# Whole-row shuffle stores, and x stored and loaded by pairs of rows, in a two-layer decoder step

## Chip, cores and metric

The kernel runs on all eight cores of one Trainium2 chip, every core with one prompt sequence and 16 sample tokens of its own and with the same weights; the cores exchange nothing. The metric is device time in microseconds (us) of the slowest core.

## What is computed

Two layers, each an RMSNorm, a mixer with two branches, and a gated feed-forward network with a short causal convolution. The reference, cut to the core of a layer:

```python
h = rmsnorm(x, norm1_g[l])
proj = h @ w_in[l]                      # u_pool | u_ssm | gate logits pool | gate logits ssm
y_pool, hp = pool_mixer(u_pool, ...)    # windows 2/4/8/16, minus the token, then 128 -> 256 per group
y_s, hr, hi = ssm_mixer(u_ssm, ...)     # 32 groups of 16 channels, 64 complex states, scan; + D * u
y_ssm = glu_out(y_s, w_glu[l])          # gelu, then a gated product
x = x + (gate_pool * y_pool + gate_ssm * y_ssm) @ w_out[l]
h2 = rmsnorm(x, norm2_g[l])
f, hc = conv_ffn(h2, st_conv[l], w_up[l], conv_w[l], conv_b[l], w_down[l])
x = x + f                               # after both layers: y = rmsnorm(x, norm_f_g)
```

A core has 2048 + 16 prompt positions, 16 sample tokens, a model width of 1024 and a feed-forward width of 2816. Shapes in the trace: x is 8 row tiles (m) of 128 channels; the feed-forward width is 22 tiles (j).

## The kernel before

**Units.** The 2064 prompt positions are cut into three blocks of 688; the third carries the 16 sample tokens as well. A unit u is block u % 3 of layer u // 3, so there are six, 0 to 5; units 2 and 5 hold a third block ("last"). The feed-forward network of unit u and the mixer of unit u + 1 are interleaved. In TensorE's order (`pe_order`, written out by hand) one round is: the head of mixer u + 1 (the product with w_in for u, L651); 22 up tiles of unit u (L771 and L776), with four pieces of the state-space input product between them (L669, which reads U8, after up tiles 0, 3, 7 and 11) and four of its output product (L689 to L691, after up tiles 17 to 20); the down projection (L793); then the tail of mixer u + 1 (`tail`: gates L709, GLU L718, pool branch L726, output L740). Three PSUM buffers go round for all large products.

**The shuffles.** The state-space branch works on chunks of 8 positions, so u and y pass through DRAM to change their layout: channels on the partitions on one side, 16 channels x 8 positions on the other. A unit has 86 chunks (`CH`), a last unit 102 (`CB`, one for each sample more). `shuffle_u` stores four tiles of usT into scr1 (L448) and loads U8 from it (L453); `shuffle_y` stores four tiles of Y8 into scr2 (L463) and loads ysT (L467). In the trace both scratch tensors are called scr. All four tiles are laid out for 102 chunks, also where 86 are used. VectorE's `y_skip` adds D * u to ysT when it has landed, ScalarE's `y_gelu` makes gy from that, which the GLU products read. VectorE's `pool` uses memory that Y8 lies in, so it waits until all four tiles are in scr2.

**Who orders what.** Each engine has a program of its own, in the order written. SP issues all shuffles and all moves of x, GpSimd all weight loads (f32 in DRAM, bf16 in SBUF), into a ring of four tiles `wr`. In VectorE's order the down projection's accumulators are emptied by `x_down(u, m)`: m = 0 and 1, then `y_skip` of all four tiles, then m = 2 to 7 with the pool branch between them.

**x.** Two buffers X hold the x of two units. At the end of a unit SP stores the eight row tiles (to scrx in the first layer, L527; to the result y_allT in the second, after the final norm, L530), waits for all of them, and loads the x of unit u + 2 into the same buffer (`load_x`, L474; from x_tT for layer 0, from scrx for layer 1). The norm of that next x is computed in the tail before it: ScalarE squares six row tiles after m = 5 of its tail, VectorE two, and both wait for all eight loads; behind ScalarE's squares in its order stand the tanh of the gates of m = 6 (L945), which free the gates' PSUM buffers.

```python
e.wait_ge(s_xs[u % 2], 128 * (u // 2 + 1))          # SP: all eight stores of the unit, then load_x(u + 2)
...
e.wait_ge(s_x[u % 2], 128 * (u // 2 + 1))           # ScalarE, square("n1", u, 0): all eight loads
```

## Time and profile before

| what | value |
|---|---|
| two timed runs | 2222.04 and 2326.96 us, median 2274.5 us |
| the profiled execution: its own time | 2188.27 us |
| its span (slowest core, core 7) | 2186.4 us; the eight cores 2147.1 to 2186.4 us |
| TensorE busy, mean granted clock on core 7 | 79% of the span, 0.902 |
| VectorE, ScalarE busy | 52%, 28% |
| DMA packets | 166561, of these 104912 under 512 bytes |
| SP's hardware queue | 116736 packets, 67.24 MB |
| GpSimd's software queue (weights) | 49680 packets, 167.53 MB |

The span runs from the first to the last instruction of the slowest core. A share of busy time is a mean over stages with different limits, so the places that matter are looked up one by one: which wait of TensorE ends last there, and what ended it. A DMA's time is from its issue to its landing and holds the time it queues behind others.

### The profile page before, as it was taken

The page shows a single profiled execution, that of the slowest core. Times are in us where ns is not written, and L with a number is a line of the kernel's source. Part 1 is how long each engine was busy: PE and PEld are TensorE (multiplying, and loading weights), DVE is VectorE, ACT ScalarE, POOL GpSimd, SP SyncE. Part 2 cuts the span into 40 slices and gives each one's busy share as a digit, 9 for nine tenths or more (in the row PEclk, how much of TensorE's full clock was granted, in tenths as well). Part 3 has the DMA queues.
Part 4 walks back from the last instruction along what each step waited for, and adds up shares of the span by engine and source line. Part 5 has one row for each costly group of instructions (what it writes and reads, how often), then busy time and mean ns, then how long its engine had stood idle before and what let it go on. Part 6 is the DMA issues. An engine that isn't in the chain of part 4 may idle for free.

```text
span 2186.4 us, 31092 instructions; the slowest of 8 cores (2147.1 to 2186.4 us)
## 1 busy us (share of the span) xinstructions
PE 1731.0 (79%) x11680; PEld 1101.3 (50%) x11680; DVE 1133.2 (52%) x1539; ACT 619.2 (28%) x784; POOL 182.8 (8%) x349
## 2 busy tenths in 40 slices
PE   1422259799799988979799689698969988998976
PEld 1211136466466655645455456465646655664644
DVE  7265155385346782535682445482545872555622
ACT  2625023233123322123231133232223321323311
POOL 0000000001010101100001010011100101100100
PEclk9665579899899999989999899899989999998988
DMA  7150824967885759977859986659766759674694
GB/s 161 61 65 0 118 45 82 95 113 90 147 174 103 127 88 106 210 166 82 109 97 116 102 165 80 103 103 109 119 155 113 117 83 116 110 146 78 107 71 101
DMA packets 166561, 236.76 MB, mean 108 GB/s; under 512 B 104912, under 2 KB 107216, under 8 KB 165584
## 3 DMA queue, kind: packets, MB, share of 16 engines
q0 software_dynamic: 49680, 167.53, 53.2%
q1 hardware_dynamic: 116736, 67.24, 15.9%
q8 instruction: 97, 1.59, 0.3%
q14 instruction: 48, 0.39, 0.1%
HBM read 370.53 MB, written 33.00 MB: 185 GB/s over the span
## 4 chain that ended last, share of the span: by engine, by line
PE 47%; DMA 27%; DVE 14%; issue 5%; ACT 4%; SPq 2%; DVEq 0%; ACTq 0%; POOLq 0%
PE pm L771 11%; DMA scr<-Y 11%; PE pm L776 9%; PE pm L709 7%; PE pm L793 5%; PE pm L740 5%; DMA U<-scr 4%; PE pm L718 3%; DMA scrx<-X 3%; DMA wr<-down_tiles 2%; DMA ysT<-scr 2%; PE pm L651 2%; DVE T L1025 2%; DMA X<-scrx 2%; DVE cb L1028 2%
## 5 line engine op out<-in xcount | busy, mean ns | idle before, releaser
L793 PE MATMUL pm<-a_ff,wr 128*128 128x344 bf16 (+1 forms) x2112 | 337.1, 324 | 74.0 <-DMA wr<-down_tiles 53.0
L771 PE MATMUL pm<-h,wr 128*128 128x346 bf16 (+1 forms) x2112 | 350.0, 318 | 23.8 <-DVE a_ff L1025 14.1
L1028 DVE SCALAR_TENSOR_TENSOR cb<-pm,vecs,cb 128x688 f32<-128x688 f32 (+1 forms) x264 | 247.7, 938 | 194.1 <-ACT cb L992 134.1
L776 PE MATMUL pm<-h,wr 128*128 128x344 bf16 (+1 forms) x2112 | 335.1, 310 | 0.0
L793 PEld LDWEIGHTS pm<-a_ff,wr 128*128 128x128 bf16 x2112 | 213.8, 102 | 196.3 <-issue 79.5
L709 PE MATMUL pm<-h,wr 128*128 128x344 bf16 (+1 forms) x1536 | 249.1, 317 | 44.1 <-ACT tz L945 44.1
L771 PEld LDWEIGHTS pm<-h,wr 128*128 128x128 bf16 x2112 | 203.5, 99 | 147.1 <-issue 36.4
L776 PEld LDWEIGHTS pm<-h,wr 128*128 128x128 bf16 x2112 | 205.7, 97 | 109.3
L709 PEld LDWEIGHTS pm<-h,wr 128*128 128x128 bf16 x1536 | 152.6, 100 | 126.0 <-issue 46.3
L1008 ACT ACTIVATE cb<-cb 128x688 f32<-128x688 f32 (+1 forms) x132 | 103.3, 783 | 336.1 <-DVE cb L1028 336.0
L992 ACT ACTIVATE cb<-pm,vecs 128x688 f32<-128x688 f32 (+1 forms) x132 | 122.8, 931 | 192.1 <-PE pm L771 189.6
L718 PE MATMUL pm<-gy,wG 128*128 128x344 bf16 (+1 forms) x768 | 125.2, 313 | 58.3 <-ACT gy L924 55.6
L1025 DVE TENSOR_TENSOR a_ff<-cb,pm 128x688 bf16<-128x688 f32 (+1 forms) x132 | 115.4, 875 | 88.3 <-ACT cb L1008 66.0
L561 POOL DMA_DIRECT2D wr<-up_tiles x132 | 69.8, 529 | 672.1 <-PE pm L776 556.5
L718 PEld LDWEIGHTS pm<-gy,wG 128*128 128x128 bf16 x768 | 74.8, 98 | 99.0 <-issue 61.7
L651 PE MATMUL pm<-h,wr 128*128 128x344 bf16 (+1 forms) x768 | 120.5, 316 | 5.1 <-DVE h L1028 4.3
L1028 DVE SCALAR_TENSOR_TENSOR h<-X,vecs,rstd 128x688 bf16<-128x688 f32 (+1 forms) x96 | 85.5, 934 | 68.9 <-ACT rstd L873 68.9
L740 PE MATMUL pm<-mg,wr 128*128 128x344 bf16 (+1 forms) x768 | 114.8, 310 | 6.7 <-DVE mg L1028 6.7
L1025 DVE TENSOR_TENSOR X<-X,pm 128x688 f32<-128x688 f32 (+1 forms) x48 | 42.1, 876 | 142.8 <-PE pm L793 139.9
L859 ACT ACTIVATE sq<-X 128x688 bf16<-128x688 f32 (+1 forms) x90 | 66.6, 777 | 167.3 <-DVE X L1025 68.3
L651 PEld LDWEIGHTS pm<-h,wr 128*128 128x128 bf16 x768 | 75.0, 99 | 49.2 <-issue 11.7
L1028 DVE SCALAR_TENSOR_TENSOR tp<-tp,pm 128x688 f32<-128x688 f32 (+1 forms) x48 | 42.0, 876 | 110.0 <-ACT tp L945 110.0
(171 smaller groups left out, 1519.2 us busy)
## 6 DMA issues: line engine op xcount, KB each, us to landing
wr<-up_tiles POOLq DMA_DIRECT2D x132, 512.0 KB, 5.9
wr<-down_tiles POOLq DMA_DIRECT2D x66, 512.0 KB, 14.4
wr<-gate_tiles POOLq DMA_DIRECT2D x48, 512.0 KB, 8.9
wr<-u_tiles POOLq DMA_DIRECT2D x24, 512.0 KB, 5.9
wG<-glu_tiles POOLq DMA_DIRECT2D x48, 256.0 KB, 13.1
wr<-out_tiles POOLq DMA_DIRECT2D x24, 512.0 KB, 5.3
...
```

What stands on the lines that cost most here:

```text
L561: e.dma_start(out=wr[i % NRING][:], in_=w_dram[kind][lay(u), k]).then_inc(s_w[i % NRING], 16)
L651: ins = e.matmul(pt[:, hi, 0:n], lhsT=wt[:, k, (c % 2) * 128:(c % 2) * 128 + 128], rhs=h1[:, k, hi * n:hi * n + n], start=k == 0, stop=k = ...
L709: ins = e.matmul(pt[:, hi, 0:n], lhsT=gt[:, k, c:c + 128], rhs=h1[:, k, hi * n:hi * n + n], start=k == 0, stop=k == KT - 1)
L718: ins = e.matmul(pt[:, hi, 0:n], lhsT=zt[:, k, c:c + 128], rhs=gy[:, k, hi * n:hi * n + n], start=k == 0, stop=k == 3)
L740: ins = e.matmul(pt[:, hi, 0:n], lhsT=wt[:, k, (m % 2) * 128:(m % 2) * 128 + 128], rhs=mg[:, k, hi * n:hi * n + n], start=k == 0, stop=k = ...
L771: ins = e.matmul(p_g[:, hi, 0:n + 2], lhsT=wt[:, k, 0:128], rhs=h2[:, k, hi * n:hi * n + n + 2], start=k == 0, stop=k == KT - 1)
L776: ins = e.matmul(p_v[:, hi, 0:n], lhsT=wt[:, k, 128:256], rhs=h2[:, k, 2 + hi * n:2 + hi * n + n], start=k == 0, stop=k == KT - 1)
L793: ins = e.matmul(pt[:, hi, 0:n], lhsT=wt[:, f % 16, :], rhs=a_ff[:, k, hi * n:hi * n + n], start=k == 0, stop=k == FT - 1)
L992: e.activation(out=two(cb_, n), in_=p_g[:, :, 0:n], func=AF.Identity, scale=V(V_CW + l * 3 * FT + j), bias=V(V_CB + l * FT + j)).then_inc( ...
L1008: e.activation(out=cb_[:, 0:2 * n], in_=cb_[:, 0:2 * n], func=AF.Gelu_apprx_tanh).then_inc(s_gc, 1)
L1025: return e.tensor_tensor(out=out, in0=a, in1=c, op=op)
L1028: return e.scalar_tensor_tensor(out=out, in0=a, scalar=s, in1=c, op0=op0, op1=op1)
```

## The change

Both scratch tensors exist twice, for 86 and for 102 chunks, and usT, ysT and Y8 are packed to the chunk count of the unit (views `usT(t, cb)`, `ysT(t, cb)`, `Y8(i, cb)` of one flat row for each partition). A store of usT then moves one run of 8 x 86 elements for each partition. The layout of scr2 is turned round: it now holds Y8's rows as they are, and the regrouping is done by the load of ysT, which becomes eight DMAs of 16 partitions each. For x, each semaphore of stores and of loads becomes four, one for each pair of row tiles. SP's waits for stores move into `load_x`, ahead of each pair's two loads; ScalarE waits for the loads pair by pair, VectorE for the last pair.

```diff
-    scr1 = nc.dram_tensor("scr1", [512, 8, CB], BF16, kind="Internal").ap()
-    scr2 = nc.dram_tensor("scr2", [512, 8, CB], BF16, kind="Internal").ap()
+    scr1 = [nc.dram_tensor("scr1_%d" % c, [512, 8, c], BF16, kind="Internal").ap() for c in (CH, CB)]
+    scr2 = [nc.dram_tensor("scr2_%d" % c, [512, 8, c], BF16, kind="Internal").ap() for c in (CH, CB)]
...
+    def rows8(t, i, cb):
+        return t[:, i, 0:8 * cb].rearrange("p (s c) -> p s c", s=8)
...
-                    e.dma_start(out=scr1[t * 128:(t + 1) * 128, :, 0:cb], in_=usT[:, t, :, 0:cb]).then_inc(s_scr1[t], 16)
+                    e.dma_start(out=scr1[is_last(v)][t * 128:(t + 1) * 128], in_=usT(t, cb)).then_inc(s_scr1[t], 16)
...
-                                in_=scr1[(t - 1) * 128:t * 128].rearrange("(g q) s c -> (q s) g c", q=16)[:, :, 0:cb]).then_inc(s_u8[t - 1], 16)
+                                in_=scr1[is_last(v)][(t - 1) * 128:t * 128].rearrange("(g q) s c -> (q s) g c", q=16)).then_inc(s_u8[t - 1], 16)
...
-                        e.wait_ge(s_ysl[i], 16 * v)
-                    e.dma_start(out=scr2[i * 128:(i + 1) * 128].rearrange("(g q) j c -> (q j) g c", q=16)[:, :, 0:cb],
-                                in_=Y8[:, 8 * i:8 * i + 8, 0:cb]).then_inc(s_scr2[i], 16)
+                        e.wait_ge(s_ysl[i], 128 * v)
+                    e.dma_start(out=scr2[is_last(v)][i * 128:(i + 1) * 128], in_=Y8(i, cb)).then_inc(s_scr2[i], 16)
                 if i > 0:
                     e.wait_ge(s_scr2[i - 1], 16 * (v + 1))
-                    e.dma_start(out=ysT[:, i - 1, :, 0:cb], in_=scr2[(i - 1) * 128:i * 128, :, 0:cb]).then_inc(s_ysl[i - 1], 16)
+                    src = scr2[is_last(v)][(i - 1) * 128:i * 128].rearrange("(q j) g c -> g q j c", j=8)
+                    for g in range(8):
+                        e.dma_start(out=ysT(i - 1, cb)[16 * g:16 * g + 16], in_=src[g]).then_inc(s_ysl[i - 1], 16)
...
             for m in range(KT):
+                if v >= 2 and m % 2 == 0:
+                    e.wait_ge(s_xs[v % 2][m // 2], 32 * (v // 2))
+                    if lay(v) == 1:
+                        e.wait_ge(s_xs[b % 2][m // 2], 32 * (b // 2 + 1))
...
-                e.dma_start(out=X[v % 2][:, m, 0:nt], in_=src).then_inc(s_x[v % 2], 16)
+                e.dma_start(out=X[v % 2][:, m, 0:nt], in_=src).then_inc(s_x[v % 2][m // 2], 16)
...
             if u + 2 < NU:
-                e.wait_ge(s_xs[u % 2], 128 * (u // 2 + 1))
-                if lay(u + 2) == 1:
-                    w = blk(u + 2)
-                    e.wait_ge(s_xs[w % 2], 128 * (w // 2 + 1))
                 load_x(u + 2)
...
-                if kind == "n1":
-                    e.wait_ge(s_x[u % 2], 128 * (u // 2 + 1))
...
+            if kind == "n1" and m % 2 == 0:
+                e.wait_ge(s_x[u % 2][m // 2], 32 * (u // 2 + 1))
...
             if kind == "n1" and m == 6:
-                e.wait_ge(s_x[u % 2], 128 * (u // 2 + 1))
+                e.wait_ge(s_x[u % 2][3], 32 * (u // 2 + 1))
```

The rest of the diff writes the same views where ScalarE and VectorE read and write usT, ysT and Y8, and the stores of x into the four semaphores.

Three places show how SP's program changes; a row has the line, the shapes (a DMA's shape is partitions or rows x runs x elements) and the semaphores waited for. First the shuffle of u in unit 1, of before and then of the changed kernel (scr_86 is the scratch tensor for 86 chunks):

```order
L448 DMA scr<-usT 1024x1x86 [waits act_usT,U8_landed0]
L448 DMA scr<-usT 1024x1x86 [waits act_usT,U8_landed1]
L453 DMA U_74<-scr 128x8x86 [waits scr1_stored0,act_gy]
L448 DMA scr<-usT 1024x1x86 [waits act_usT,U8_landed2]
L453 DMA U_74<-scr 128x8x86 [waits scr1_stored1,act_gy]
```

```order
L462 DMA scr_86<-usT 128x688 [waits act_usT,U8_landed0]
L462 DMA scr_86<-usT 128x688 [waits act_usT,U8_landed1]
L467 DMA U_74<-scr_86 128x8x86 [waits scr1_stored0,act_gy]
L462 DMA scr_86<-usT 128x688 [waits act_usT,U8_landed2]
L467 DMA U_74<-scr_86 128x8x86 [waits scr1_stored1,act_gy]
```

The order stands; the stores go from 1024 runs of 86 elements to 128 runs of 688, the loads keep their 1024 runs. In unit 2 the store was a row of 816 elements for each partition before, too.

Second the shuffle of y in unit 1, before and changed:

```order
L463 DMA scr<-Y_87 128x8x86 [waits act_Y8,ysT_landed0]
L463 DMA scr<-Y_87 128x8x86 [waits act_Y8,ysT_landed1]
L467 DMA ysT<-scr 128x8x86 [waits scr2_stored0]
L463 DMA scr<-Y_87 128x8x86 [waits act_Y8,ysT_landed2]
L467 DMA ysT<-scr 128x8x86 [waits scr2_stored1]
```

```order
L477 DMA scr_86<-Y_87 128x688 [waits act_Y8,ysT_landed0]
L477 DMA scr_86<-Y_87 128x688 [waits act_Y8,ysT_landed1]
L482 DMA ysT<-scr_86 16x8x86 [waits scr2_stored0]
L482 DMA ysT<-scr_86 16x8x86 x7
L477 DMA scr_86<-Y_87 128x688 [waits act_Y8,ysT_landed2]
L482 DMA ysT<-scr_86 16x8x86 [waits scr2_stored1]
L482 DMA ysT<-scr_86 16x8x86 x7
```

Each load becomes eight issues ahead of the next store. In the last units a load was one run for each partition, as the row of unit 2 shows, before and changed:

```order
L467 DMA ysT<-scr 128x816 [waits scr2_stored0]
```

```order
L482 DMA ysT<-scr_102 16x8x102 [waits scr2_stored0]
L482 DMA ysT<-scr_102 16x8x102 x7
```

There it goes from 128 runs to 1024. Third the load of unit 3's x at the end of unit 1, before and changed (x1 is the buffer that is stored and loaded, x0 the one whose stores of block 0 the load reads back):

```order
L527 DMA scrx<-X_93 128x688 [waits dve_x_down] x8
L474 DMA X_93<-scrx 128x688 [waits x_stored1,x_stored0]
L474 DMA X_93<-scrx 128x688 x7
```

```order
L546 DMA scrx<-X_93 128x688 [waits dve_x_down] x8
L493 DMA X_93<-scrx 128x688 [waits x1_stored0,x0_stored0]
L493 DMA X_93<-scrx 128x688
L493 DMA X_93<-scrx 128x688 [waits x1_stored1,x0_stored1]
L493 DMA X_93<-scrx 128x688
L493 DMA X_93<-scrx 128x688 [waits x1_stored2,x0_stored2]
L493 DMA X_93<-scrx 128x688
L493 DMA X_93<-scrx 128x688 [waits x1_stored3,x0_stored3]
L493 DMA X_93<-scrx 128x688
```

The eight loads follow the eight stores as before, with four waits among them where one stood ahead.

## Rows read from the trace of the kernel before

**Rows 1.** The page: packets, MB and time of SP's queue; the chain's shares.

```profile
q1 hardware_dynamic: 116736, 67.24, 15.9%
...
PE 47%; DMA 27%; DVE 14%; issue 5%; ACT 4%; SPq 2%; DVEq 0%; ACTq 0%; POOLq 0%
```

**Rows 2.** TensorE's waits: line, what ended them, us in total, times, longest us.

```profile
PE pm L793 <- DMA wr<-down_tiles: 53.0, 13, 8.5
PE pm L709 <- ACT tz L945: 44.1, 7, 17.5
PE pside L669 <- DMA U<-scr: 43.8, 3, 16.6
...
PE pm L793 <- DVE X L1025: 21.0, 4, 9.7
```

**Rows 3.** Timeline of TensorE: start us, us, instructions [idle before, what ended it].

```profile
424.43 0.79 PE L669 MATMUL pside<-U,Bin 128*64 128x86 bf16 x16 [14.55 <-DMA U<-scr]
...
973.38 4.57 PE L709 MATMUL pm<-h,wr 128*128 128x352 bf16 x16 [15.35 <-ACT tz L945]
...
1304.53 4.49 PE L709 MATMUL pm<-h,wr 128*128 128x344 bf16 x16 [6.38 <-ACT tz L945]
...
1634.18 4.74 PE L709 MATMUL pm<-h,wr 128*128 128x344 bf16 x16 [17.53 <-ACT tz L945]
```

**Rows 4.** DMA issues in unit 1's shuffle of u: count, KB, median us to landing.

```profile
scr<-usT SPq DMA_DIRECT2D x4, 172.0 KB, 18.7
```

**Rows 5.** The same in unit 2, 690 to 722 us.

```profile
scr<-usT SPq DMA_DIRECT2D x4, 204.0 KB, 5.5
U<-scr SPq DMA_DIRECT2D x4, 204.0 KB, 5.9
```

**Rows 6.** Stretches behind two waits: length, busy times, PEclk granted, DMA share, GB/s.

```profile
424.50:429.00 4.50, 4.50 (x33) 2.70 (x34) 0.00 (x0) 0.00 (x0) 0.00 (x0) 0.61 1.10 49
...
973.50:978.00 4.50, 4.50 (x18) 2.38 (x17) 0.89 (x1) 0.38 (x1) 0.00 (x0) 0.55 0.01 4
```

**Rows 7.** The chain that ended last: start us, us, what (a DMA to landing).

```profile
387.53 9.35 DMA scr<-usT
...
528.93 2.47 PE pm L771 x16
536.24 2.48 PE pm L771 x16
540.54 44.00 DMA scr<-Y
584.61 2.92 DMA ysT<-scr
...
918.46 33.70 DMA scrx<-X
957.09 11.26 DMA X<-scrx
969.17 3.43 ACT sq L859 x5
...
1250.50 22.31 DMA scrx<-X
...
1604.56 11.67 DMA y_allT<-X
1620.49 8.59 DMA X<-scrx
```

**Rows 8.** Timeline of VectorE in unit 0, the first pool and y_skip.

```profile
277.49 0.89 DVE L1025 TENSOR_TENSOR sc<-upT 128x703 f32<-128x703 bf16 x1 [51.39 <-DMA scr<-Y]
...
293.69 3.47 DVE L1028 SCALAR_TENSOR_TENSOR ysT<-usT,vecs,ysT 128x688 bf16<-128x688 bf16 x4
```

**Rows 9.** Timeline of SP's issues: start us, us of issuing, DMAs.

```profile
263.00 0.58 SPq L467 DMA_DIRECT2D ysT<-scr  x1
...
952.28 5.24 SPq L474 DMA_DIRECT2D X<-scrx  x8
```

More of the change, by code:

```diff
@@ L215, in build_program @@
     upT = A.new("upT", [128, 4, 16 + NTM], BF16)
-    usT = A.new("usT", [128, 4, 8, CB], BF16)
+    usT_ = A.new("usT", [128, 4, 8 * CB], BF16)
     gy, _ = A.at("gy", [128, 4, NTM], BF16, A.off["usT"])
     U8 = A.new("U8", [128, 32, CB], BF16)
-    ysT, _ = A.at("ysT", [128, 4, 8, CB], BF16, A.off["U8"])
+    ysT_, _ = A.at("ysT", [128, 4, 8 * CB], BF16, A.off["U8"])
     X = [A.new("X0", [128, KT, NTM]), None]
@@ L235, in build_program @@
     stcs, _ = A.at("stcs", [128, FT, 16, 2], F32, o_)
-    Y8, o_ = A.at("Y8", [128, 32, CB], BF16, g0_)
+    Y8_, o_ = A.at("Y8", [128, 4, 8 * CB], BF16, g0_)
     hs_t, o_ = A.at("hs_t", [128, 4, 16, 16], F32, o_)
@@ L334, in build_program @@
     s_kb = sem("act_Kb")
-    s_x = [sem("x_landed%d" % i) for i in range(2)]
-    s_xs = [sem("x_stored%d" % i) for i in range(2)]
+    s_x = [[sem("x%d_landed%d" % (i, q)) for q in range(4)] for i in range(2)]
+    s_xs = [[sem("x%d_stored%d" % (i, q)) for q in range(4)] for i in range(2)]
     s_out = sem("out_stored")
@@ L416, in p_free, with usT, ysT, Y8 @@
                 "yp": (s_mz, 16 * u + 2 * i + 1), "z1": (s_mz, 16 * u + 2 * i + 2), "out": (s_xo, 8 * u + i + 1)}[kind]
+    def rows8(t, i, cb):
+        return t[:, i, 0:8 * cb].rearrange("p (s c) -> p s c", s=8)
+    def usT(t, cb):
+        return rows8(usT_, t, cb)
+    def ysT(t, cb):
+        return rows8(ysT_, t, cb)
+    def Y8(i, cb):
+        return rows8(Y8_, i, cb)
     def two(ap, n):
@@ L430, in sp_program @@
         for m in range(KT):
-            e.dma_start(out=X[0][:, m, 0:TBP], in_=x_tT[m * 128:(m + 1) * 128, 0:TBP]).then_inc(s_x[0], 16)
+            e.dma_start(out=X[0][:, m, 0:TBP], in_=x_tT[m * 128:(m + 1) * 128, 0:TBP]).then_inc(s_x[0][m // 2], 16)
         e.dma_start(out=vecs[:], in_=vecs_d).then_inc(s_vec, 16)
@@ L542, in sp_program @@
         for i in range(2):
-            e.wait_ge(s_xs[i], 128 * NU // 2)
+            for q in range(4):
+                e.wait_ge(s_xs[i][q], 32 * NU // 2)
     def pool_program(e):
@@ L883, in u_ssm @@
                 c0 = n // 8
-                e.copy(out=usT[:, t, :, 0:c0], in_=pt[:, 0, 0:n].rearrange("p (c s) -> p s c", s=8))
-                e.copy(out=usT[:, t, :, c0:CH], in_=pt[:, 1, 0:n - NSM].rearrange("p (c s) -> p s c", s=8))
-                e.copy(out=usT[:, t, 0, CH:CB], in_=pt[:, 1, n - NSM:n]).then_inc(s_us, 1)
+                e.copy(out=usT(t, CB)[:, :, 0:c0], in_=pt[:, 0, 0:n].rearrange("p (c s) -> p s c", s=8))
+                e.copy(out=usT(t, CB)[:, :, c0:CH], in_=pt[:, 1, 0:n - NSM].rearrange("p (c s) -> p s c", s=8))
+                e.copy(out=usT(t, CB)[:, 0, CH:CB], in_=pt[:, 1, n - NSM:n]).then_inc(s_us, 1)
             else:
-                e.copy(out=usT[:, t, :, 0:CH].rearrange("p s (a c) -> p s a c", a=2),
+                e.copy(out=usT(t, CH).rearrange("p s (a c) -> p s a c", a=2),
                        in_=pt[:, :, 0:n].rearrange("p a (c s) -> p s a c", s=8)).then_inc(s_us, 1)
@@ L914, in y_out @@
                 e.wait_ge(s_hp, 2 * v + 2)
-            e.copy(out=Y8[:, 8 * i:8 * i + 8, 0:cb].rearrange("p (g a) c -> p a g c", a=2),
+            e.copy(out=Y8(i, cb).rearrange("p (g a) c -> p a g c", a=2),
                    in_=pside[:, :, 0:4 * cb].rearrange("p a (g c) -> p a g c", g=4)).then_inc(s_y8, 1)
@@ L923, in y_gelu @@
                         e.wait_ge(s_scr1[i], 16 * (v + 1))
+                cb = chunks(v)
                 ins = e.activation(out=gy[:, t, 0:TBP].rearrange("p (c s) -> p c s", s=8),
-                                   in_=ysT[:, t, :, 0:CH].rearrange("p s c -> p c s"), func=AF.Gelu_apprx_tanh)
+                                   in_=ysT(t, cb)[:, :, 0:CH].rearrange("p s c -> p c s"), func=AF.Gelu_apprx_tanh)
                 if is_last(v):
-                    ins = e.activation(out=gy[:, t, TBP:TBP + NSM], in_=ysT[:, t, 0, CH:CB], func=AF.Gelu_apprx_tanh)
+                    ins = e.activation(out=gy[:, t, TBP:TBP + NSM], in_=ysT(t, CB)[:, 0, CH:CB], func=AF.Gelu_apprx_tanh)
                 ins.then_inc(s_gy, 1)
@@ L1371, in y_skip @@
             for t in range(4):
-                e.wait_ge(s_ysl[t], 16 * (v + 1))
-                stt(ysT[:, t, :, 0:cb], usT[:, t, :, 0:cb], V(V_SSD + lay(v) * 4 + t), ysT[:, t, :, 0:cb], ALU.mult, ALU.add).then_inc(s_yst, 1)
+                e.wait_ge(s_ysl[t], 128 * (v + 1))
+                stt(ysT(t, cb), usT(t, cb), V(V_SSD + lay(v) * 4 + t), ysT(t, cb), ALU.mult, ALU.add).then_inc(s_yst, 1)
         def pool(v, g):
@@ L1514, in dve_program @@
                 e.wait_ge(s_pm, 40 * v)
-                e.memset(usT[:, :, 1:8, CH:CB], 0.0).then_inc(s_uz, 1)
+                e.memset(usT_[:].rearrange("p t (s c) -> p t s c", s=8)[:, :, 1:8, CH:CB], 0.0).then_inc(s_uz, 1)
             for m in range(KT):
```

4 lines of the change are left out of this document (2 added, 2 removed).

## The prediction

> **What bounds the kernel now.** I read the page first: on the chain of work that ended last TensorE holds 47% and transfers 27%, so for a good part of the span nothing computes and a DMA is awaited [rows 1]. The list of TensorE's waits says where. From unit 1 on four kinds matter [rows 2]: its first matmul on U8 waits for the shuffle of u (43.8 us in 3 waits); the gate matmuls wait for a tanh of ScalarE (44.1 us in 7); the down projection waits for weight tiles (53.0 us in 13) and for VectorE to empty an accumulator (21.0 us in 4). TensorE's timeline shows single ones: 14.55 us in front of U8, and 15.35, 6.38 and 17.53 us in front of the gates [rows 3]. The gates are held because ScalarE stands in its squares of the next unit's x: in the chain those run right after the last x load landed, at 968.4 (957.09 + 11.26) and at 1629.1 us (1620.49 + 8.59) [rows 7]. VectorE is late in the down projection because y_skip stands ahead of x_down(2) in its order and waits for ysT; in the first of these the last piece of ysT landed at 587.5 us (584.61 + 2.92), 47.0 us after the store of the last Y8 tile was issued (540.54) [rows 7]. All of this is transfer time on SP's hardware queue, beside the weight loads.
>
> **Part 1, the store of u.** In units 1, 3 and 4 a store was 1024 runs of 172 bytes; it becomes 128 runs of 1376. Units 2 and 5 show the price in the same place: there the rows were whole already (128x816 in the order rows), and a store landed in 5.5 us and a U8 load in 5.9; in unit 1 a store took 18.7 [rows 4, 5]. There are three waits for U8, in units 1, 3 and 4, and none in 2 and 5. In unit 1 the first store was issued at 387.53 and TensorE wanted U8 at 409.9 (424.43 - 14.55) [rows 3, 7], 22.3 us later; 5.5 + 5.9 = 11.4 us fits with 11 us to spare. I take all: **-43.8**. Bounds: 0, if rows of 1376 bytes were no better, and 43.8.
>
> **Part 2, the x pairs.** Before, all eight loads waited for all eight stores, and ScalarE's first square for all eight loads. Now two loads wait for two stores, and ScalarE's six squares need pairs 0 to 2 only; pair 3 goes to VectorE's last two squares, behind which stands merge(6). Suppose pair 2 comes as late as two loads behind the last store. First case: last store 952.2 (918.46 + 33.70), eight loads in 16.2 us, 2.0 each; 952.2 + 4.0, two of the five squares of 3.43 us (1.4), and 0.8 from the last square to TensorE (969.17 + 3.43 to 973.38) give 958.4, against a wait that began at 958.0 (973.38 - 15.35): 0.4 left. Second: last store 1272.8 (1250.50 + 22.31), wanted at 1298.2, 25 us later: nothing left. Third: last store 1616.2 (1604.56 + 11.67), eight loads in 12.9, 1.6 each, ready at 1621.6, wanted at 1616.7: 4.9 left [rows 3, 7]. 39.3 - 5.3 = **-34**. Bounds: 0, if the loads sit behind the stores in the queue anyway, and 39.3. SP's waits now stand between the loads; behind them wait only the later pairs and, some 50 us later, the next shuffle of u.
>
> **The clock behind those waits.** In the 4.5 us after a long wait the granted clock is 0.61 (behind U8) or 0.55 (behind the gates), so near the lower level, 1.2 GHz [rows 6]. Against the full 2.4 GHz that loses 4.5 x 0.39 = 1.8 and 4.5 x 0.45 = 2.0 us. Three U8 waits and two gate waits go: 5.4 + 4.0 = **-9.4** (0 to 11.4).
>
> **Part 3, the shuffle of y.** The store falls from 1024 to 128 runs everywhere. The load keeps 1024 runs and becomes eight DMAs of 16 partitions; in units 2 and 5, where a load was 128 whole rows, it rises to 1024. So a tile goes from 2048 to 1152 runs in units 0, 1, 3 and 4, and stays at 1152 in units 2 and 5. With part 1 the hardware queue's packets should fall by 16 x 896 + 24 x 896 - 8 x 896 = 28672, from 116736 to about 88000 [rows 1]. What that is worth is the least certain term. A scr2 store took 44.00 us from issue to landing in the first down projection, and the ysT load behind it, with nothing ahead, 2.92 [rows 7]: it is the queue that costs, and the loads, now the larger half, stay in it and still meet the weight tiles. Down projections beside mixers 1, 3 and 4 can gain; the two beside 2 and 5 should not. The three hold 41.8 us of the 74.0 of [rows 2] (the rest lies beside mixers 2 and 5 and in the last unit, where no shuffle runs); between 0 and 41.8 I take about half, **-20**.
>
> Unit 0 waits too: VectorE's pool stands 51.39 us, until 277.49, for the last of four scr2 stores [rows 8]. They queue behind the eight loads of X1, which stay; the first ysT load began at 263.00 [rows 9], so at most 14.5 us can go. I take **-6**, since store 3 still sits behind a load of 1024 runs.
>
> **What it costs.** 168 more issues on SP. Eight X loads are issued in 5.24 us, 0.65 each [rows 9], so a tile's load holds SP 4.6 us longer. Y8 tiles come 7.31 us apart (528.93, 536.24) [rows 7], so SP is back before the next; without that cover it would be up to 18 us a unit on the last load. ScalarE's and VectorE's added semaphore waits stand in for one and hold nothing new. I take 0; the upper end is rival B.
>
> **Sum.** 43.8 + 34 + 9.4 + 20 + 6 = 113.2. The profiled execution took 2188.3 us (span 2186.4 and 1.9 around it): **2075 us**, -5.2%. The two timed runs lie above it, at 2222.0 and 2327.0; their median, 2274.5, is 3.9% higher. The same 113 us off that median gives 2161, which the range has to hold.
>
> **Rivals.**
> A. The x pairs bring nothing: loads of pair 0 stand in one queue behind stores of pairs 2 and 3 and land no sooner. Against it: eight loads took 16.2 and 12.9 us after the last store, and six of the eight no longer start there [rows 7]. 2075 + 34 + 4 = 2113. Chance 0.12.
> B. Slower: the eight small loads are served one after another. With T us for a tile, four tiles end at 4T - 14.6 us after the last Y8 (the first load starts two Y8 tiles, 14.6 us, ahead), against 47.0 now; unit 0 ends at 263.0 + 4T against y_skip at 293.69 [rows 7 to 9]. Loss over five units and unit 0: 5(4T - 61.6) + 4T - 30.7 = 24T - 339. If each of the eight took the 2.92 us of the ysT load with nothing ahead, T = 23.4: loss 223, while parts 1, 2 and the clock still give 87: 2188 - 87 + 223 = 2324. It turns slower from 24T = 426, T = 17.7, 2.2 us for each small load. Against it: eight X loads, each sixteen times as large, landed within 16.2 us [rows 7], so queued DMAs overlap. Chance 0.05.
> C. The small loads land as far apart as the X loads, 2.0 us, whatever their size: T = 16, a loss of 24 x 16 - 339 = 45, and 2188 - 87 + 45 = 2146. Against it: the X loads carry sixteen times the bytes. Chance 0.08. The Trainium skill, "DMA: Bandwidth & Descriptors", would put it here: its section "Anatomy of one DMA" gives each DMA about 2.0 us of fixed cost, and "Rules for kernel authors" wants transfers under 64 KB joined, where a small load here has 21.5 KB; taken one by one, that too is 16 us a tile and 2146.
> D. Whole rows are no faster, and only x gains: 2188 - 34 - 4 = 2150. Against it rows 5 beside rows 4. Chance 0.05.
> E. The down projections gain all 41.8 us: 2075 - 22 = 2053. For it: TensorE's waits there are all for transfers or for what waits on them. Chance 0.12.
>
> **How the numbers follow.** The forecast has 0.58 (by itself 2055 to 2100). Faster by over 2% means under 2144.5; a smaller difference a measurement of this kernel cannot tell from none. Forecast, A and E are faster: 0.82. C and D lie within 2%: 0.13. B: 0.05. The range runs from 2035 (E, all 14.5 us of unit 0 and the other outer bounds) to 2165 (C, D and the median's level).
>
> **What would show it.** Right: no TensorE wait for U8; a store of u at 3 to 7 us in every unit; gate waits near 10 us in all, with at most one long one, in the tail of unit 4; about 88000 hardware packets; down waits near 54 us. Wrong: ysT landing later than 47 us after the last Y8, or y_skip after 294 us in unit 0 (B, C), or X landing over 10 us after the last x store (A).

## The result, and the profile after

The changed kernel takes 2053.37 us (median of 11 runs), beside 2205.08 us for the kernel before in the same comparison (10 runs): a ratio of 0.9386, 95% interval 0.9345 to 0.9427. Medians are of all runs; the ratios, and the mean spans given below, take only the runs in which no die was slowed by a lower granted clock, and three of the last experiments, beside which only one run of the kernel before was of that kind, have no ratio and are read by their stages. The forecast was 2075 us, in a range of 2035 to 2165. The profiled execution took 2047.84 us, 140.4 less than that of before.

The kernel before differs from chip to chip. Its mean span (over the eight cores and the runs compared) is 2183.3 us on the chip of the first four experiments, 2172.1 us on that of the next four and 2152.6 us on that of the last one; the traced execution, which stands as "before" in the tables below, has 2168.5 us. So each experiment has a ratio to the runs beside it, and where stages of traces from different chips are subtracted, some of the difference can be the chip's.

The page of the changed kernel: the span, SP's queue (packets, MB, share of 16 engines' time), the chain's shares, and the down weights (count, KB, median us from issue to landing).

```profile
span 2046.0 us, 31299 instructions; the slowest of 8 cores (2024.6 to 2046.0 us)
...
q1 hardware_dynamic: 90752, 67.25, 12.8%
...
PE 60%; DVE 14%; DMA 12%; issue 5%; SPq 4%; ACT 4%; DVEq 0%; ACTq 0%; POOLq 0%
...
wr<-down_tiles POOLq DMA_DIRECT2D x66, 512.0 KB, 7.5
```

The same row of the page of before:

```profile
wr<-down_tiles POOLq DMA_DIRECT2D x66, 512.0 KB, 14.4
```

Beside [rows 1], transfers hold 12% of the chain where they held 27%, and TensorE 60% where it held 47%. A down weight tile now lands in 7.5 us in the median; before it took 14.4.

TensorE's waits in the changed kernel (line, what ended them; us in total, times, longest us), to be read beside [rows 2]. L734 is the GLU (L718 before), L725 the gates (L709), L809 the down projection (L793).

```profile
PE pm L734 <- ACT gy L941: 45.5, 4, 43.7
PE pm L725 <- ACT tz L962: 40.9, 7, 14.3
PE pm L809 <- DMA wr<-down_tiles: 26.1, 6, 16.3
```

The wait for U8 (43.8 us) and the down projection's wait for VectorE (21.0 us) are gone from the list. The wait for down weights went from 53.0 to 26.1 us. The gate waits hardly moved: 44.1 to 40.9 us.

A wait list is of one core, the slowest. For sums I cut TensorE's timeline of every core into stages, each from its first product to the first of the next, and took the mean over the eight cores. "Heads" holds unit 0's own first work, "tails" gates, GLU and pool branch, "out" the output projections; 93 us ahead of the first head are in "all" alone, which is thus the mean span of the traced execution. The columns behind "after" are four of the experiments, told below.

| us | before | after | u and y, no pairs | x pairs alone | u alone | y alone |
|---|---|---|---|---|---|---|
| heads | 311.3 | 298.1 | 299.0 | 315.1 | 310.8 | 304.8 |
| up | 782.7 | 734.4 | 735.5 | 786.8 | 734.8 | 787.8 |
| down | 428.2 | 372.7 | 379.2 | 453.1 | 452.5 | 373.2 |
| tails | 423.0 | 408.6 | 424.8 | 408.6 | 428.1 | 420.0 |
| out | 130.1 | 130.6 | 130.6 | 129.8 | 130.3 | 131.4 |
| all | 2168.5 | 2037.5 | 2062.2 | 2186.1 | 2149.8 | 2109.7 |

So of 131.0 us, 55.5 went from the down projections, 48.3 from the up tiles (where U8 is awaited), 14.4 from the tails, and 13.2 from the heads, 10.8 of that in unit 0.

**The store of u.** DMA issues in unit 1's shuffle of u, 375 to 420 us, and in its shuffle of y, 490 to 540 us (count, KB, median us to landing):

```profile
U<-scr SPq DMA_DIRECT2D x3, 172.0 KB, 5.2
scr<-usT SPq DMA_DIRECT2D x2, 172.0 KB, 5.3
...
ysT<-scr SPq DMA_DIRECT2D x32, 21.5 KB, 6.5
scr<-Y SPq DMA_DIRECT2D x3, 172.0 KB, 2.2
```

A store lands in 5.3 us where it took 18.7 [rows 4], as whole rows did in unit 2 [rows 5]. A store of Y8 lands in 2.2 us, where the one in the chain of before took 44.00 [rows 7].

**The shuffle of y.** SP's issues in the changed kernel, unit 0, unit 1, and the write of o_cp in unit 2 (start us, us of issuing, DMA, count):

```profile
247.49 5.02 SPq L482 DMA_DIRECT2D ysT<-scr  x8
253.03 0.33 SPq L477 DMA_DIRECT2D scr<-Y  x1
253.47 4.93 SPq L482 DMA_DIRECT2D ysT<-scr  x8
258.49 0.52 SPq L477 DMA_DIRECT2D scr<-Y  x1
...
507.87 0.33 SPq L477 DMA_DIRECT2D scr<-Y  x1
...
1103.74 11.43 SPq L526 DMA_DIRECT2D o_cp<-gsn  x1
```

And VectorE's timeline (start us, us, instruction [idle before, what ended it]): the first pool of unit 0, then the last y_skip of unit 1.

```profile
260.86 0.89 DVE L1042 TENSOR_TENSOR sc<-upT 128x703 f32<-128x703 bf16 x1 [41.06 <-DMA scr<-Y]
...
537.42 0.94 DVE L1045 SCALAR_TENSOR_TENSOR ysT<-usT,vecs,ysT 128x688 bf16<-128x688 bf16 x1 [5.75 <-DMA ysT<-scr]
```

In unit 1 the last ysT is there at 537.4 us, 29.5 us after the last store of Y8 was issued (507.87); before it was 47.0 us [rows 7]. Eight small loads take SP 5.0 us to issue, 0.6 each; one lands 6.5 us after its issue in the median, the latest of the 32 after 17.9. In unit 0 the pool starts after 41.06 us of waiting, 51.39 before [rows 8].

**The x pairs.** The chain that ended last (start us, us to the next link, what), the moves of x at the ends of units 1 and 2 (SPq is an issue on SP):

```profile
846.35 26.40 DMA scrx<-X
873.23 30.43 DMA X<-scrx
...
1123.40 17.56 SPq L546
...
1146.04 34.57 DMA scrx<-X
1181.08 31.29 DMA X<-scrx
```

ScalarE's squares after the first of these:

```profile
892.14 1.43 ACT L875 ACTIVATE sq<-X 128x688 bf16<-128x688 f32 x2
896.70 1.44 ACT L875 ACTIVATE sq<-X 128x688 bf16<-128x688 f32 x2 [3.13 <-DMA X<-scrx]
903.74 1.44 ACT L875 ACTIVATE sq<-X 128x688 bf16<-128x688 f32 x2 [5.59 <-DMA X<-scrx]
```

And TensorE's timeline: the three gate waits that answer to [rows 3], then the two long waits left in the down projections (beside mixer 3, and in the last unit).

```profile
905.97 4.72 PE L725 MATMUL pm<-h,wr 128*128 128x352 bf16 x16 [9.50 <-ACT tz L962]
1214.66 3.92 PE L725 MATMUL pm<-h,wr 128*128 128x344 bf16 x16 [14.27 <-ACT tz L962]
1505.65 4.75 PE L725 MATMUL pm<-h,wr 128*128 128x344 bf16 x16 [12.67 <-ACT tz L962]
...
1136.52 12.64 PE L809 MATMUL pm<-a_ff,wr 128*128 128x352 bf16 x64 [6.72 <-DMA wr<-down_tiles]
1987.40 36.03 PE L809 MATMUL pm<-a_ff,wr 128*128 128x352 bf16 x224 [16.33 <-DMA wr<-down_tiles]
```

The squares do go pair by pair, but pair 2 (row tiles 4 and 5, counted from pair 0) is there only at 903.7 us. That is 31 us after its own second store landed (846.35 + 26.40 = 872.75) and 24 us after the last of the eight stores did (879.44). A load of x takes 30.43 us where one took 11.26 [rows 7]. From the issue of the first store to the landing of the last load it was 65.8 us before (902.60 to 968.35) and is 63.2 us now (842.16 to 905.39). What all eight loads had waited for in one piece they now spend in the queue, among the other pairs' stores. In unit 2 the issue of a single x store holds SP for 17.56 us, 8 us after the write of o_cp was issued.

### The profile page after: what moved, and what is told of

Same layout as the page of the kernel before. It is cut to its first block, busy times and chain, and to the rows that moved or that the text cites. A ratio compares the mean times of both kernels' runs of the same rounds, so it can differ in the third digit from the quotient of the medians.

```text
span 2046.0 us, 31299 instructions; the slowest of 8 cores (2024.6 to 2046.0 us)
## 1 busy us (share of the span) xinstructions
PE 1703.6 (83%) x11680; PEld 1092.5 (53%) x11680; DVE 1132.6 (55%) x1539; ACT 618.9 (30%) x784; POOL 182.5 (9%) x349
## 3 DMA queue, kind: packets, MB, share of 16 engines
q1 hardware_dynamic: 90752, 67.25, 12.8%
## 4 chain that ended last, share of the span: by engine, by line
PE 60%; DVE 14%; DMA 12%; issue 5%; SPq 4%; ACT 4%; DVEq 0%; ACTq 0%; POOLq 0%
PE pm L787 13%; PE pm L792 11%; PE pm L809 11%; PE pm L725 7%; PE pm L756 5%; PE pm L667 5%; DMA X<-scrx 4%; PE pm L734 3%; DMA scrx<-X 3%; DMA wr<-down_tiles 2%; DVE T L1042 2%; DVE cb L1045 2%; PE pside L651 2%; SPq L546 2%; DMA scr<-Y 1%
## 5 line engine op out<-in xcount | busy, mean ns | idle before, releaser
L787 PE MATMUL pm<-h,wr 128*128 128x346 bf16 (+1 forms) x2112 | 343.9, 314 | 19.3 <-DVE a_ff L1042 14.1
L809 PE MATMUL pm<-a_ff,wr 128*128 128x344 bf16 (+1 forms) x2112 | 317.7, 313 | 26.1 <-DMA wr<-down_tiles 26.1
L725 PE MATMUL pm<-h,wr 128*128 128x344 bf16 (+1 forms) x1536 | 249.0, 317 | 40.9 <-ACT tz L962 40.9
L809 PEld LDWEIGHTS pm<-a_ff,wr 128*128 128x128 bf16 x2112 | 208.1, 99 | 134.6 <-issue 28.0
L725 PEld LDWEIGHTS pm<-h,wr 128*128 128x128 bf16 x1536 | 152.5, 100 | 122.7 <-issue 43.2
L734 PE MATMUL pm<-gy,wG 128*128 128x344 bf16 (+1 forms) x768 | 125.7, 313 | 49.0 <-ACT gy L941 45.5
L1045 DVE SCALAR_TENSOR_TENSOR h<-X,vecs,rstd 128x688 bf16<-128x688 f32 (+1 forms) x96 | 85.5, 933 | 68.3 <-ACT rstd L889 68.3
L734 PEld LDWEIGHTS pm<-gy,wG 128*128 128x128 bf16 x768 | 74.8, 98 | 90.0 <-issue 52.7
L756 PEld LDWEIGHTS pm<-mg,wr 128*128 128x128 bf16 x768 | 74.7, 98 | 45.8 <-issue 8.6
```

The costliest lines, as they stand in the source:

```text
L725: ins = e.matmul(pt[:, hi, 0:n], lhsT=gt[:, k, c:c + 128], rhs=h1[:, k, hi * n:hi * n + n], start=k == 0, stop=k == KT - 1)
L734: ins = e.matmul(pt[:, hi, 0:n], lhsT=zt[:, k, c:c + 128], rhs=gy[:, k, hi * n:hi * n + n], start=k == 0, stop=k == 3)
L756: ins = e.matmul(pt[:, hi, 0:n], lhsT=wt[:, k, (m % 2) * 128:(m % 2) * 128 + 128], rhs=mg[:, k, hi * n:hi * n + n], start=k == 0, stop=k = ...
L787: ins = e.matmul(p_g[:, hi, 0:n + 2], lhsT=wt[:, k, 0:128], rhs=h2[:, k, hi * n:hi * n + n + 2], start=k == 0, stop=k == KT - 1)
L809: ins = e.matmul(pt[:, hi, 0:n], lhsT=wt[:, f % 16, :], rhs=a_ff[:, k, hi * n:hi * n + n], start=k == 0, stop=k == FT - 1)
L1045: return e.scalar_tensor_tensor(out=out, in0=a, scalar=s, in1=c, op0=op0, op1=op1)
```

## The experiments

**Whose gain is it?** Four kernels carry parts of the change. The first is the changed kernel with both shuffles, and x as before:

```diff
-    s_x = [[sem("x%d_landed%d" % (i, q)) for q in range(4)] for i in range(2)]
+    s_x = [sem("x_landed%d" % i) for i in range(2)]
...
-                if v >= 2 and m % 2 == 0:
-                    e.wait_ge(s_xs[v % 2][m // 2], 32 * (v // 2))
...
+                e.wait_ge(s_xs[u % 2], 128 * (u // 2 + 1))
```

> Both shuffles as changed; x stored and loaded as before, all eight at once. In the traces the summed stages of TensorE, averaged over the cores, fell by 131 us, of which 14 in the tails where the gates wait for x. Theory 1 (the x pairs are bound by the transfers themselves and bring little): this kernel keeps nearly all, 112 to 122 us off, a ratio of 0.945 to 0.950 to the kernel before, and gate waits of 45 to 60 us. Theory 2 (the x pairs are worth the 34 to 38 us that were forecast, and the shorter down projection, which makes the gates ask earlier, ate them): without the pairs the earlier gates wait longer still, 70 us or more in all, only 90 to 100 us off, ratio 0.955 to 0.96.

Measured: 2076.48 us, ratio 0.9418 (0.9317 to 0.9519); stages 2062.2 us. Its gate waits, 46.2 us on the slowest core, are as theory 1 has them. By the traces the pairs are worth 24.7 us on top of the shuffles: 16.2 in the tails, 6.5 in the down projections. The two kernels did not run beside each other, though, and the intervals of their ratios overlap (0.9317 to 0.9519, and 0.9345 to 0.9427). The second has the pairs alone, the shuffles of the kernel before.

> Only the x pairs; both shuffles as before. Theory 1: loads that no longer wait for all stores share the queue and the engines with them and with the weight loads, the last pair lands hardly sooner; gate waits fall from 44 to 30 to 40 us, ratio 0.993 to 0.998. Theory 2: gate waits fall to 10 us, 34 to 38 us off, ratio 0.983 to 0.985.

Measured: 2197.64 us, ratio 0.9992 (0.9951 to 1.0032). TensorE's waits there:

```profile
PE pm L808 <- DMA wr<-down_tiles: 74.6, 16, 19.4
...
PE pside L684 <- DMA U<-scr: 48.3, 3, 17.9
PE pm L724 <- ACT tz L961: 30.4, 7, 13.2
PE pm L808 <- DVE X L1041: 25.7, 5, 10.5
```

Alone they bring nothing. Beside the trace of before the tails lose 14.4 us, as they do in the whole change, and the down projections, which still have the short stores of y, are 24.9 us longer. How much of these 24.9 us comes from the pairs is open: the kernel before is itself 14.8 us longer on this chip (2183.3 against 2168.5 us of mean span), and there is no trace of it from there. The third is the kernel before with the shuffle of u alone changed.

```diff
-                    e.dma_start(out=scr1[t * 128:(t + 1) * 128, :, 0:cb], in_=usT[:, t, :, 0:cb]).then_inc(s_scr1[t], 16)
+                    e.dma_start(out=scr1[is_last(v)][t * 128:(t + 1) * 128], in_=usT(t, cb)).then_inc(s_scr1[t], 16)
```

> Only the store of u as whole rows; y and x as before. Forecast: the three waits for U8 (43.8 us) and the slow clock behind them go, 45 to 50 us off, ratio 0.977 to 0.980, with down waits unchanged near 74 us. Rival (the gain of u is met again as longer waits in the down projection or at the gates, since these are bound by transfers): 20 to 30 us off, ratio 0.986 to 0.991.

Measured: 2188.89 us, ratio 0.9813 (0.9649 to 0.9977), an interval from two runs of this kernel that holds forecast and rival alike. The U8 wait is gone and the up tiles lose 47.9 us, but beside the trace of before the down projections are 24.3 us longer and the tails 5.1:

```profile
PE pm L723 <- ACT tz L960: 66.2, 7, 21.2
...
PE pm L807 <- DMA wr<-down_tiles: 54.8, 14, 9.5
PE pm L807 <- DVE X L1040: 31.0, 5, 13.6
```

The fourth has the shuffle of y alone, again against the kernel before:

```diff
-                    e.dma_start(out=scr2[i * 128:(i + 1) * 128].rearrange("(g q) j c -> (q j) g c", q=16)[:, :, 0:cb],
-                                in_=Y8[:, 8 * i:8 * i + 8, 0:cb]).then_inc(s_scr2[i], 16)
+                    e.dma_start(out=scr2[is_last(v)][i * 128:(i + 1) * 128], in_=Y8(i, cb)).then_inc(s_scr2[i], 16)
```

> Only the shuffle of y turned round (whole rows stored, eight loads of 16 partitions); u and x as before. Forecast theory (runs count, whichever way they go): the down projections beside mixers 2 and 5, whose runs stay at 1152 a tile, keep their waits of about 9 us each, and the whole gives 25 to 30 us, ratio 0.986 to 0.989. Rival (short runs written to DRAM are what is dear, short runs read from it are cheap): all five down projections lose nearly all their waits, also beside mixers 2 and 5, and with unit 0 it gives 60 to 70 us, ratio 0.968 to 0.973.

Measured: 2131.36 us, ratio 0.9666 (0.9585 to 0.9747):

```profile
PE pside L684 <- DMA U<-scr: 46.5, 3, 18.8
PE pm L808 <- DMA wr<-down_tiles: 38.5, 8, 12.6
PE pm L724 <- ACT tz L961: 32.5, 7, 14.3
PE pm L808 <- DVE X L1041: 9.2, 2, 7.1
```

The ratio is near that of the rival (short runs written are dear, short runs read are cheap), and far from that of the forecast theory, which counts runs whichever way they go. The down projections lose 55.0 us, all of what they lose in the whole change. By unit they go from 66.4, 64.8, 82.1, 62.2, 63.4 and 89.4 us to 52.4, 58.4, 73.8, 51.3, 51.4 and 85.8. The second and the fifth, beside mixers 2 and 5, lose 6.4 and 12.0, though the runs of a tile there stay at 1152. u alone and y alone bring 18.7 + 58.8 = 77.5 us of stages; both together 106.3. These sums set the traces beside the one of before, and so hold the difference of chips. Over all runs compared, on the one chip where these four ran, the mean span is 2183.3 us for the kernel before, 2143.9 for u alone (two runs, 2149.8 and 2138.1), 2111.2 for y alone and 2061.1 for both: gains of 39.4, 72.1 and 122.2. The parts, 111.5 together, then fall 10.7 us short of the whole, less than the two runs of u alone lie apart. So it is not shown that u alone gives part of its gain back.

**Do the loads' 1024 runs cost anything?** In the changed kernel the eight regrouping loads become one load of whole rows. The regrouping is thus left out; the bytes are the same.

```diff
-                    src = scr2[is_last(v)][(i - 1) * 128:i * 128].rearrange("(q j) g c -> g q j c", j=8)
-                    for g in range(8):
-                        e.dma_start(out=ysT(i - 1, cb)[16 * g:16 * g + 16], in_=src[g]).then_inc(s_ysl[i - 1], 16)
+                    e.dma_start(out=ysT(i - 1, cb), in_=scr2[is_last(v)][(i - 1) * 128:i * 128]).then_inc(s_ysl[i - 1], 16)
```

> The changed kernel with the eight loads of ysT replaced by one load of whole rows, without the regrouping (its y is therefore not the reference's): 128 runs and one issue a tile in place of 1024 runs and eight issues. It prices what the eight small loads cost. Theory 1 (the loads are cheap, only SP's issuing counts, and that only in unit 0, where nothing hides it): unit 0 is 8 us shorter (two tiles of eight issues at 0.63 us stand ahead of the last scr2 store), the down projections stay within 3 us of 373 in all; 8 to 11 us off the changed kernel, ratio to the kernel before 0.933 to 0.935. Theory 2 (the 1024 runs still weigh on the weight loads): down projections beside mixers 2 and 3 lose their remaining 5.8 and 13.2 us of waits as well, 20 to 30 us off, ratio 0.925 to 0.929.

Measured: 2038.75 us, ratio 0.9284 (0.9236 to 0.9332). With 24192 packets fewer (66560) the down projections stay at 372.3 us, where the changed kernel has 372.7. In the sum, short runs that are read cost nothing there, where short runs that were written cost 55 us; single down projections differ by some us either way (beside mixer 2 from 58.3 to 63.4, beside mixer 3 from 68.2 to 64.9). The 7.9 us that it gains lie in unit 0, where SP's next store stands behind eight issues; here it stands behind one, and VectorE's pool waits 36.41 us instead of 41.06:

```profile
254.73 0.38 SPq L477 DMA_DIRECT2D scr<-Y  x1
255.24 0.35 SPq L480 DMA_DIRECT2D ysT<-scr  x1
255.69 0.41 SPq L477 DMA_DIRECT2D scr<-Y  x1
```

The Trainium skill, "DMA: Bandwidth & Descriptors", section "Specifications", says that below 512 bytes a transfer is done as read-modify-write. That fits the side on which the cost is found; that the cost is this very mechanism no run here shows.

**What holds the x pairs?** First the bytes: for the three units whose x goes round, half of each row is left out of the stores, and half of it out of the loads from scrx.

```diff
-                e.dma_start(out=X[v % 2][:, m, 0:nt], in_=src).then_inc(s_x[v % 2][m // 2], 16)
+                e.dma_start(out=X[v % 2][:, m, lo:nt], in_=src).then_inc(s_x[v % 2][m // 2], 16)
```

> The changed kernel with half the columns of x stored at the end of units 1, 2 and 3 and half of them loaded for units 3, 4 and 5 (the other half is left out, so the result is not the reference's); same number of DMAs, waits and squares. Theory 1 (the time from the first x store to the last x load is the transfers' own, so it goes with the bytes): the gate waits fall from 41 to 10 to 15 us, 20 to 30 us off the changed kernel, ratio to the kernel before 0.925 to 0.930. Theory 2 (it is fixed by the order of the queue and by waiting from pair to pair, not by bytes): gate waits stay at 30 to 41 us, 0 to 8 us off, ratio 0.935 to 0.939.

Then the order: ScalarE's and VectorE's squares, and TensorE's sum of them, come one step of the tail later (the transfers as they are). The table has both, and in its last five columns the experiments that follow.

```diff
-                if m == 5 and v + 1 < NU:
+                if m == 6 and v + 1 < NU:
```

> The changed kernel with the squares of the next x one gate tile later (after m = 6 in place of m = 5 on ScalarE and VectorE, and the sum of squares on TensorE after m = 7). A gate tile is about 7.4 us, so if the gates only wait for x to land, each of the three long waits falls by up to 7.4 us: 15 to 20 us off the changed kernel, ratio to the kernel before 0.930 to 0.932. If rstd then comes late for the next head, that takes back 2 to 5 us a unit: 0 to 8 us off, ratio 0.935 to 0.939.

| us | after | whole-row load | half of x | late squares | late short writes | both late | + X1 | + tables | again |
|---|---|---|---|---|---|---|---|---|---|
| heads | 298.1 | 290.2 | 299.7 | 298.7 | 297.8 | 300.6 | 285.4 | 284.2 | 285.6 |
| up | 734.4 | 735.0 | 736.0 | 737.1 | 734.4 | 735.4 | 735.9 | 735.2 | 734.9 |
| down | 372.7 | 372.3 | 365.9 | 368.0 | 346.6 | 346.8 | 348.3 | 342.0 | 343.0 |
| tails | 408.6 | 407.4 | 388.5 | 387.4 | 401.1 | 389.2 | 393.3 | 390.3 | 390.8 |
| out | 130.6 | 131.0 | 131.3 | 124.8 | 133.6 | 125.4 | 125.0 | 125.6 | 126.4 |
| all | 2037.5 | 2029.1 | 2014.6 | 2008.7 | 2006.6 | 1990.0 | 1981.0 | 1969.7 | 1973.7 |

Half of x: 2028.14 us, ratio 0.9230 (0.9203 to 0.9257); the tails lose 20.1 us. So it is the bytes of the moves, not the waits between them. Late squares: 2030.22 us, ratio 0.9228 (0.9200 to 0.9255), better than expected. The tails lose 21.2 us with all bytes moved, since the squares now come when x is there; in the tail of mixer 2 ScalarE's six run in one piece, without a wait, and the gate waits fall from 40.9 to 6.5 us. Of the late squares' ScalarE timeline and TensorE's waits:

```profile
913.99 4.10 ACT L875 ACTIVATE sq<-X 128x688 bf16<-128x688 f32 x6
```

```profile
PE pm L725 <- ACT tz L962: 6.5, 7, 1.6
PE pm L756 <- DVE mg L1045: 1.1, 1, 1.1
```

The five output projections each lose a wait of 1.1 us as well, which I had not looked for.

**What holds the down projections that are still long?** Beside mixer 3 and in the last unit SP writes o_csn and o_cp, new states of the convolution, as 2816 runs each, of 64 and of 8 bytes (176 and 22 KB over 2816). Here they are issued after the loads of x, and in the last unit behind its sixth `x_down`, ahead of its stores of the result. The part that is taken out:

```diff
-            if is_last(u):
-                e.wait_ge(s_g, FT * (l + 1))
-                e.dma_start(out=o_csn[:, l], in_=gsn[:, :, 2:2 + NSM]).then_inc(s_csn, 16)
-                e.dma_start(out=o_cp[:, l], in_=gsn[:, :, 0:2]).then_inc(s_csn, 16)
```

> The changed kernel with the two result stores of short runs (o_csn with 64 bytes and o_cp with 8 bytes a run, 2816 runs each) moved out of the down projections of units 2 and 5: behind the load of x in unit 2, behind the sixth x_down in unit 5. Theory 1 (short runs written to DRAM starve the weight loads): the waits of those two down projections, 13.2 us beside mixer 3 and about 10 to 16 us in the last, nearly go; 20 to 25 us off the changed kernel, ratio to the kernel before 0.927 to 0.930, even if the end grows by 3 us. Theory 2 (what is left there is the weight loads' own pace): 0 to 6 us off, ratio 0.936 to 0.939.

Measured: 2019.27 us, ratio 0.9200 (0.9155 to 0.9245). The down projection beside mixer 3 falls from 68.2 to 52.9 us, the last one from 89.1 to 76.3. The wait for down weights more than halves:

```profile
PE pm L813 <- DMA wr<-down_tiles: 11.9, 8, 2.4
```

SP's issue of o_cp, in its new place in unit 2:

```profile
1155.06 26.50 SPq L555 DMA_DIRECT2D o_cp<-gsn  x1
```

It now holds SP for 26.50 us, behind which nothing is due (SP's next issue is the store of u at 1234 us), and the tail of mixer 3, whose x no longer stands behind these writes on SP, falls from 68.6 to 61.5 us. The output projection beside the writes' new place grows from 19.9 to 22.9 us, on core 1 by a wait of 3.80 us for a tile of its weights. This fits the cause found in the shuffle of y, on writes that the change did not touch: short runs written to DRAM hold up the weight loads beside them. As their 198 KB move with them, this run alone does not tell runs from bytes.

**Both, and what then stands first.** The two edits together:

> The changed kernel with the edits of two earlier runs together: VectorE's and ScalarE's last squares of the next unit's x wait for pair 3 one step later (that alone took the stages from 2037.5 to 2008.7 us), and the short rows of o_csn and o_cp are written after the loads of x or, in the last unit, ahead of the last y stores (alone 2006.6). Theory 1: the two take away different waits (gates and output projections; the down projections beside mixer 3 and of the last unit), so they add: 2037.5 - 28.8 - 30.9 = 1977.8 us of stages, about 1990 us, ratio 0.905 to 0.912. Rival: both took the same time out of the one queue, and what one gives back the other has already: 2005 us of stages, ratio 0.918 to 0.922.

Measured: 2000.12 us; stages 1990.0, where adding the two gains gave 1977.8. Of the 12.2 us missing, 9.3 lie in the tails, where the two apart had gained 21.2 and 7.5 and together gain 19.4, and 4.9 in the down projections (4.7 and 26.1 apart, 25.9 together). Some of it is one stage that both had shortened: the tail of mixer 3, 68.6 us in the changed kernel, takes 64.7 and 61.5 apart and 62.4 together. Not explained is the tail of mixer 4: 66.3 us with late squares alone, and 71.1 to 75.9 in this kernel and the three that follow. Over all runs compared the mean span is 2037.8 us in the changed kernel, 2012.7 and 2010.0 with one edit and 1992.2 with both, so that 7.3 us are missing. Next, unit 0's load of X1 goes behind its shuffle of y:

```diff
-        e.wait_ge(s_set, 2)
-        load_x(1)
         shuffle_y(0)
+        load_x(1)
```

> The run before this one, and in unit 0 the load of X1 (eight transfers) is issued behind the shuffle of y instead of ahead of it. Theory 1: the pool of unit 0 waits for the scr2 stores only because they queue behind the X1 loads; without them VectorE's pool starts some 15 to 20 us earlier and unit 0 shortens by as much: ratio 0.897 to 0.903. Rival: the pool then waits for something else that ends at the same time (the last Y8 tile, or the stores' own time), and X1 comes late for unit 1's first squares: no gain or a loss of up to 10 us, ratio 0.907 to 0.915.

Measured: 1990.91 us; stages 1981.0, 9.0 less instead of 15 to 20. Unit 0's head does fall by 14.2 us, and the tails of that execution are 4.1 longer. Last, the reload of the layer's tables goes behind the load of X3:

> The run before this one, and the reload of the layer's tables at the end of unit 1 is issued behind the load of X3 instead of ahead of the shuffle of y. Theory 1: the one down projection that is still 58 us long beside mixer 2 (others 51 to 53) is held by these table loads, and the x transfers of that unit get room: 3 to 8 us less, ratio lower by 0.001 to 0.004. Rival: the tables then come late for the first matmuls of mixer 3, which wait for them: 0 to 10 us more.

Measured: 1983.56 us; stages 1969.7. The down projection beside mixer 2 falls from 58.3 to 52.2 us, as that theory has it; no wait for the tables appears. The same kernel once more, for a ratio:

> The kernel of the run before this one (late squares, late short writes, X1 behind the shuffle of unit 0, tables behind the load of X3) once more, for a ratio with an interval. Stage sums so far fell 2037.5, 1990.0, 1981.0, 1969.7 us. Theory 1: these hold on another chip, so 1975 to 1990 us and a ratio of 0.895 to 0.905, 1.6 to 2.2% under the best single edit (0.920). Rival: the last two steps (9.0 and 11.3 us) lay in the scatter of one execution, and the ratio stays at 0.907 to 0.912.

Measured: 1981.19 us, ratio 0.9137 (0.9094 to 0.9180); stages 1973.7. The time is as expected, and the ratio is not: the kernel before took 2168 us on that chip, where the expected ratio stands on some 2200. The rival, that the last two steps were scatter, is out by the stages (1969.7 and 1973.7). On this chip and on that of the run before it this kernel has mean spans of 1974.4 and 1972.4 us, where the kernel before has 2152.6 and 2183.3 (in the first experiments): it hardly differs between the two. TensorE's waits there, and SP's and VectorE's timelines in unit 0:

```profile
PE pm L812 <- DMA wr<-down_tiles: 8.2, 5, 2.3
PE pm L728 <- ACT tz L965: 7.4, 7, 1.7
```

```profile
236.95 5.36 SPq L482 DMA_DIRECT2D ysT<-scr  x8
242.40 0.61 SPq L477 DMA_DIRECT2D scr<-Y  x1
243.11 5.37 SPq L482 DMA_DIRECT2D ysT<-scr  x8
248.58 0.53 SPq L477 DMA_DIRECT2D scr<-Y  x1
```

```profile
251.97 0.89 DVE L1045 TENSOR_TENSOR sc<-upT 128x703 f32<-128x703 bf16 x1 [29.91 <-DMA scr<-Y]
```

Unit 0 did not fall further, since with X1 out of the way the pool still waits 29.91 us, and the last two stores it waits for stand behind two groups of eight issues (10.7 us). To issue all four stores ahead of the loads was not tried.

## Why the forecast came near, and where its steps failed

The time lies 22 us under the forecast and inside its range, just under the 2055 that was given as the lower end of the likeliest case. It came near because two misses, of x and of y, went opposite ways, and that is luck: by stages x gave 23.6 us less than forecast, y 35.5 more.

- **The store of u, -43.8 and 5.4 of clock: right.** The up tiles lose 48.3 us of the 49.2 (the clock's part is in it, and was not measured apart). u alone brings 39.4 us of mean span on its chip, from two runs. The prediction took the parts as a plain sum; for u and y that is neither shown nor refuted, with 111.5 apart and 122.2 together.
- **The x pairs, -34 and 4.0 of clock: missed; 14.4 in the tails (24.7 us in all on top of the shuffles by the traces, nothing alone).** The step that failed is "Suppose pair 2 comes as late as two loads behind the last store", 4.0 us in the first case. It came 24.2 us behind (879.44 to 903.65), in the other two cases 24.0 and 13.3. By tail that gave 10.2, -0.8 and 5.3 us, where the waits were to lose 15.0, 6.4 and 12.6. Rival A told the mechanism: the loads of the early pairs sit among the stores of the late ones. The sign set for it, X landing over 10 us after the last x store, is there with 26.0, 26.2 and 15.0 us, but it could not tell: before the change it was 16.2, 26.7 and 12.9. Half of the bytes brings what the pairs were to bring. In the second case the write of o_cp holds SP up as well, as the late short writes show. The forecast of one long gate wait, 10 us in all, was three of 9.50, 14.27 and 12.67.
- **The shuffle of y in the down projections, -20: missed; 55.5.** The step that failed is that "the two beside 2 and 5 should not" gain, because their runs stay at 1152; and with it that the loads' runs "still meet the weight tiles". Both counted runs without asking which way they go. Runs written cost; runs read do not, as the whole-row load shows. The three beside mixers 1, 3 and 4 lose 37.8 us and the two beside 2 and 5 17.5. So rival E, which gives 2053 and has 41.8 for those three, had the size nearer, though it too left the two out. The down waits of core 3 are 26.1 us, where 54 were forecast.
- **Unit 0, -6: measured 10.8.** The pool waits 10.3 us less, inside the bound of 14.5.
- **What it costs, 0: right in units 1 to 5, wrong in unit 0.** The cover named, Y8 tiles 7.31 us apart, is not there in unit 0, where all tiles are done and SP's issues set the pace: the whole-row load gains 7.9 us there. Rivals B and C fall: 29.5 us after the last Y8 means T = 11.0 by the prediction's own 4T - 14.6, where B needs 23.4 and C 16, and `y_skip` runs at 277.06 us in unit 0, where it ran at 293.69 [rows 8]. The small loads overlap: eight are issued in 5.0 us, and one takes 6.5 us to landing in the median. The Trainium skill, "DMA: Bandwidth & Descriptors", section "Anatomy of one DMA", gives a DMA on GpSimd's path about 2.0 us of fixed cost. The small loads are issued by SP, and their trace does not show such a cost paid one after another.
- **Packets, about 88000: 90752.** The 2688 missing are 16 for each of the 168 added DMAs. The Trainium skill, "DMA: Bandwidth & Descriptors", section "Why a DMA increments its semaphore by 16 and not by 1", has each of up to 16 engines write the semaphore once for a DMA; the trace agrees, with 2688 / 168 = 16.

**What stays open.** In the traces with u or the x pairs eased alone the down projections are some 24 us longer than in that of before. The chip is the first rival, as the kernel before is 14.8 us longer there; a trace of it from that chip would settle how much is left. The kernels whose stores of y are whole rows do not show it. One thing seen in the traces and not tested: with those stores, two neighbouring cores that start a down projection closer together tend to take longer over it: before, in unit 0, the four pairs started 9.6, 2.6, 14.1 and 4.2 us apart and took 63.8, 68.3, 62.7 and 71.0 us. With whole rows it is 52.4 us in the mean there (y alone).
